# Part of the weight loads moved to a second DMA queue at the start of a hybrid encoder block on eight cores

**Profiler page.** One profiled execution on the slowest core, in us unless ns is written; L12 is line 12 of the kernel. 1 busy time (PEld: TensorE's weight loads), 2 busy tenths in 40 slices (PEclk: granted clock), 3 DMA queues, 4 the chain that ended last, 5 costly groups with the idle time before them and its releaser, 6 DMA issues.

```text
span 235.8 us, 2988 instructions; the slowest of 8 cores (232.8 to 235.8 us)
## 1 busy us (share of the span) xinstructions
PE 204.4 (87%) x1319; PEld 117.0 (50%) x1319; DVE 29.7 (13%) x65; ACT 33.6 (14%) x83; POOL 7.7 (3%) x24
## 2 busy tenths in 40 slices
PE   3989999999999999998669599998769879777772
PEld 1468955887453363332122156554445446556551
DVE  0520044013300200001230210000000000000003
ACT  3401401001611222110000101411111111200001
POOL 1100124000000000000000000000000000000000
PEclk9999999999999999999956959888888888888886
DMA  7999999999999999999999999999999999999951
GB/s 207 303 303 347 325 322 347 350 333 331 339 353 331 350 334 336 325 328 342 353 336 334 350 349 336 335 342 339 342 350 345 340 327 357 329 342 309 323 157 44
DMA packets 7518, 75.74 MB, mean 321 GB/s; under 512 B 849, under 2 KB 1105, under 8 KB 2385
## 3 DMA queue, kind: packets, MB, share of 16 engines
q1 hardware_dynamic: 7424, 75.42, 95.4%
q10 hardware_dynamic: 82, 0.14, 0.2%
HBM read 75.30 MB, written 0.26 MB: 320 GB/s over the span
## 4 chain that ended last, share of the span: by engine, by line
PE 51%; DMA 43%; DVE 3%; SPq 1%; ACT 0%; issue 0%; POOL 0%; DVEq 0%
DMA slots<-in_weights 41%; PE z L534 20%; PE u L588 6%; PE s L597 6%; PE z L547 6%; PE t L579 2%; PE s L641 2%; PE u L616 1%; DMA row_in<-in_row 1%; PE s L748 1%; SPq L241 1%; PE t L609 1%; PE u L710 1%; PE s L624 1%; PE s L668 1%; DVE x_own L494 1%
## 5 line engine op out<-in xcount | busy, mean ns | idle before, releaser
L534 PE MATMUL z<-slots,hT 128*64 128x256 f32 x352 | 49.5, 444 | 7.9 <-DMA slots<-in_weights 7.3
L534 PEld LDWEIGHTS z<-slots,hT 128*64 128x64 f32 x352 | 28.0, 158 | 26.0 <-DMA slots<-in_weights 9.0
L534 PE MATMUL z<-slots,xT 128*64 128x512 f32 (+1 forms) x160 | 32.6, 554 | 0.0
L748 PE MATMUL s<-slots,fT 128*64 128x128 f32 (+1 forms) x176 | 21.9, 376 | 6.6 <-DMA slots<-in_weights 6.6
L748 PEld LDWEIGHTS s<-slots,fT 128*64 128x64 f32 x176 | 13.9, 154 | 13.2 <-issue 7.3
L534 PEld LDWEIGHTS z<-slots,xT 128*64 128x64 f32 x160 | 10.9, 137 | 17.3 <-issue 16.1
L588 PE MATMUL u<-memT,slots 128*128 128x256 f32 x64 | 14.2, 381 | 0.0
L597 PE MATMUL s<-slots,memT 128*128 128x512 f32 x32 | 14.2, 595 | 0.0
L547 PE MATMUL z<-slots,xT 128*128 128x256 f32 x48 | 13.3, 444 | 0.8 <-DVE xT L383 0.8
L588 PEld LDWEIGHTS u<-memT,slots 128*128 128x128 f32 x64 | 12.0, 190 | 2.4 <-issue 0.8
L297 ACT ACTIVATE z_rows<-z,x_rstd 128x256 f32<-128x256 f32 x11 | 5.2, 474 | 54.2 <-PE z L534 47.2
(11 more groups left out here) (142 smaller groups left out, 127.3 us busy)
## 6 DMA issues: line engine op xcount, KB each, us to landing
slots<-in_weights SPq DMA_DIRECT2D x28, 2048.0 KB, 38.2
slots<-in_weights SPq DMA_DIRECT2D x11, 1024.0 KB, 42.9
slots<-in_weights SPq DMA_DIRECT2D x4, 512.0 KB, 29.9
mem_rows<-in_mem SPq DMA_DIRECT2D x1, 1024.0 KB, 17.9
slots<-in_weights SPq DMA_DIRECT2D x3, 256.0 KB, 25.6
x_in_rows<-in_x SPq DMA_DIRECT2D x1, 560.0 KB, 4.2
map_w<-in_w_map SPq DMA_DIRECT2D x1, 256.0 KB, 25.0
slots<-in_weights SPq DMA_DIRECT2D x2, 128.0 KB, 19.2
```

Source lines behind the costliest of these rows:

```text
L534: ins = pe.matmul(dst[CHUNK * b:CHUNK * b + CHUNK, :], rows, w[:, at + size * b:at + size * b + size], start=first, stop=last)
L748: ins = pe.matmul(down_bank(lo, hi)[CHUNK * b:CHUNK * b + CHUNK, :], fT[:, j, :], w[:, at + apart * b:at + apart * b + hi - lo], start=(j ...
```

**Old kernel.**

| what | value |
|---|---|
| median of three runs | 236.8 us |
| profiled execution, its own time | 237.64 us |
| its span, slowest core (all cores 232.8 to 235.8) | 235.8 us |
| PE busy | 204.4 us (87%) |
| ACT busy | 33.6 us (14%) |
| DVE busy | 29.7 us (13%) |
| bytes moved by DMA | 75.74 MB, mean 321 GB/s |
| chain that ended last | PE 51%, DMA 43% |
| 2 MB weight loads | 28, median 38.2 us from issue to landing |

**Task.**

```python
def reference(x, mem, ...):            # x (1, 512, 1024), mem (1, 256, 1024), float32
    h = rms_norm(x, norm_mix_pre)
    qa, ka, va, qx, pin, gl = split(h @ w_in)          # one combined projection
    gates = sigmoid(gl)                                # three gates of 1024 columns
    ya = window_attention(qa, ka, va, rel_bias, sinks) @ w_branch_a
    mk, mv = split(rms_norm(mem, norm_mem) @ w_mem_kv)
    yx = memory_attention(qx, mk, mv) @ w_branch_x
    yp = multiscale_pool(pin, w_pool_map, pool_scale) @ w_branch_p
    merged = gates[0] * ya + gates[1] * yx + gates[2] * yp
    x = x + rms_norm(merged @ w_out, norm_mix_post)
    h = rms_norm(x, norm_ffn_pre)
    f = (silu(h @ w_ffn_gate) * (h @ w_ffn_up)) @ w_ffn_down      # D_FF = 2816
    return x + rms_norm(f, norm_ffn_post)
```

**Patch.** The four pairs of pieces 6-7, 8-9, 10-11 and 12-13 are no longer issued by SP. ACT issues them on its own DMA queue, directly after row and before its first computation. SP issues all the other loads, in the same order and with the same waits. Destinations, sizes, semaphores and TensorE's waits stay as they were.

```diff
--- before.py
+++ after.py
@@ -54,6 +54,8 @@
 RUNS = [(p, 1) for p in range(PAIRED[0])]
 RUNS += [(p, GROUP) for p in PAIRED[::GROUP]]
 RUNS += [(p, 1) for p in range(RUNS[-1][0] + GROUP, WHOLE)]
+
+BY_ACT = (6, 8, 10, 12)
 ARRIVAL = {}
 for first, n in RUNS:
     rounds = 1 + sum(f % SLOTS == first % SLOTS for f, _ in RUNS if f < first)
@@ -229,6 +231,8 @@
 
             sp.dma_start(x_in_rows[:, :], x).then_inc(x_in, 16)
             for first, n in RUNS:
+                if first in BY_ACT:
+                    continue
                 load_run(first, n)
                 if first <= 2 < first + n:
                     sp.dma_start(mem_rows[:, :, :], mem.rearrange("(p m) d -> p m d", m=MT)).then_inc(mem_in, 16)
@@ -297,6 +301,9 @@
                 act.activation(rows_of(name)[:, 0:cols], z_of(name)[:, 0:cols], ACT.Copy, scale=scale).then_inc(z_copied, 1)
 
             act.dma_start(row_in[:, :].rearrange("o (a b) -> o a b", a=16), row.rearrange("o (a b) -> o a b", a=16)).then_inc(row_read, 16)
+            for first in BY_ACT:
+                rows = weights[P * first:P * (first + GROUP), :].rearrange("(p n) c -> p (n c)", n=GROUP)
+                act.dma_start(slots[:, first:first + GROUP, :].rearrange("p n c -> p (n c)"), rows).then_inc(slot_in[first], 16)
 
             act.wait_ge(x_in, 16)
             mean_square(x_square[:, :], x_rows[:, :], stats["x_ms"][:, 0:1]).then_inc(x_squared, 1)
```

**Outcome.** The edit cost 3.3% of the run time.

The changed kernel takes 244.9 us at the median of four executions (lowest 243.9), the kernel before 236.9 us in the same comparison: ratio 1.0331, 95% interval 1.0296 to 1.0366. That is about 8 us slower (8.0 us by the medians, 7.8 us by the ratio); the prediction said 242 us, in a range of 236 to 248.

The account below looks back on a forecast made before the run. The prediction took the kernel to be bound by its loads, with the DMA engines busy 99 to 100% from 40 to 100 us. It summed 236.8 + 3.5 (DMA idle) + 3 (clock) - 1 (opening) to about 242 us, range 236 to 248.

Parts of the forecast that it names:

- the gain in the opening: At the kernel's start, DMA share 0.69: the change can fill it, at most 1.5 us, summed as 1 us gained.
- the idle of the DMA: Where pieces 28 and 29 need slots: 3.5 us idle from the lag, plus an estimated 3 us from the clock.
- the lag at piece 4: Early in the kernel: piece 4 lands at about 52 us, TensorE used it at 32.9 us, so falls back some 19 us.
- the clock's part: In TensorE's new gaps: the granted clock falls to 0.5 to 0.6, as after earlier gaps, adding an estimated 3 us.
- the slack of the ring: Pieces 0 to 13 used at about 78.5 us, pieces 28 and 29 issued by about 94 us: slack 15.5 us.
- Two queues share about evenly: In the first loads: pieces 4 and 5 land near the end of 16.3 MB, at about 52 us.
- what the lag exceeds it by goes to the end one for one: At the slots for 28 and 29: a 19 us lag idles the DMA 3.5 us, all reaching the end.
- The second queue itself as the cause: Rival set up for the experiments: the second queue or ACT's 2.8 us of issuing costs the time; no chance given.
- The premise that TensorE was never idle before about 100 us: In the kernel before, until about 100 us: TensorE is never idle and runs behind the loads; only then meets them.
- the doubt: Early loads get over half the engines or the clock holds; lag under 15 us, time 236 us; within 2%: chance 0.45.

**Why the prediction was right, and which terms were off.**

The main cause: with four pairs of later pieces loaded beside the first ones, pieces 4 and 5 are there only at 55.5 us, TensorE runs 24.5 us late from then on, the ring's slots come free too late for the loads that follow, and the DMA, which bounds this kernel, idles for 8.0 us (mean share of the cores 0.80 instead of 1.00 from 80 to 120 us). That accounts for the about 8 us by which the kernel became slower (236.9 to 244.9 us at the median). The direction and this chain were forecast, with 242 us. The sum was short: about 5.5 us for 8.0. Of the 2.5 us that it lacked, 1.0 is the gain in the opening, which did not come, and 1.5 are in the idle of the DMA, summed as 3.5 and 3 us and measured as 8.0 us. Within these 1.5 us larger errors partly cancel, which is luck: the lag at piece 4 was 3.7 us larger than forecast, the clock's part 1.2 us smaller and the slack of the ring 1.6 us larger; 0.6 us remain.

- *The opening, the first us in which the DMA is not full, gains about 1 us.* This step failed. In the first 10 us the eight cores moved 225 GB/s on average before and 224.5 after: the loads on a second queue did not fill the opening. By the Trainium skill, "DMA: Bandwidth & Descriptors", section "Issuing engines are not separate DMA queues", loads issued by several engines end up on the same 16 DMA engines and save only time of issuing; the trace agrees, with 332 to 337 GB/s on the eight cores from 10 to 40 us on two queues and 330 to 336 GB/s on one.
- *Two queues share about evenly, so piece 4 comes at 52 us and TensorE falls back by 19 us.* Undersized: it came at 55.5 us (54.2 to 56.0 us on the eight cores), and the lag at that step was 22.7 us. They share evenly in packets, not in bytes: from 10 to 20 us ACT's queue had 151 packets and 2.21 MB, SP's 148 packets and 1.08 MB. That pieces 0 and 1 therefore come late (TensorE waited for them until 16.8 and 25.8 us) costs little by itself; pieces 4 and 5 come behind nearly all of ACT's bytes either way. The 3.5 us beyond the estimate lie mostly in the bytes: by 55.5 us the core had moved 17.3 MB (311 GB/s on average), 1.0 MB more than the 16.3 MB counted, which at 340 GB/s is about 3 us; so some of the loads that stand behind pieces 4 and 5 went ahead of their end, and why was not isolated.
- *The clock falls in the gaps and adds 3 us.* The fall came, to a granted clock of 0.51 from 25 to 30 us (the lower of its two levels, 1.2 of 2.4 GHz), but from piece 4 on it added only 1.8 us (3.68 us instead of 1.87 for the first matmuls after the last gap). The lag was 24.5 us in all, where 22 us had been summed.
- *The ring has a slack of 15.5 us, and what the lag exceeds it by goes to the end one for one.* The slack is the time from the use of pieces 0 to 13 to the moment at which the loads of pieces 28 and 29 want those slots. Right in kind, and nearly in size. Pieces 0 to 13 were used at 76.9 us in the kernel before, not 78.5, so against the estimated 94 us the slack is 17.1 us; 24.5 less 17.1 makes 7.4 us, and the DMA idled 8.0 us. Only the wait of pieces 28 and 29 had been counted; the engines also stood still ahead of 26 and 27, which wait for piece 11 (until 91.7 us). With only two of the pairs issued early, TensorE was 11.1 us late and the time was unchanged (237.7 against 237.6 us): the slack is real. With 10.3 us of TensorE's work taken out ahead of the use of piece 13, the changed kernel took 239.2 us; with as much taken out behind it, 245.3 us; and the kernel before gained nothing from the first cut (237.5 us). So it is the ring, and not TensorE's work, that carries the lag to the end.
- *The second queue itself as the cause* was the strongest rival that the runs put to the test, and falls: the same order of arrival on SP's queue alone took 244.6 us, and the four loads on ACT's queue issued behind the first pieces took 239.2 us. The 1.8 us that remain there (237.4 us for the kernel before on that chip) have another cause, in the trace: a gap of 6.0 us in TensorE, after which its clock was granted at 0.81 instead of 1.00, so that TensorE set the end.

The premise that TensorE was never idle before about 100 us in the kernel before was not quite so (3.6 us of the first 5, 0.8 us near 13 us), which changes no term. The forecast put the chance of slower by over 2% at 0.52, little more than even; the doubt was whether the first loads would get more than half of the engines or the clock would hold. Neither came: SP's queue had 34% of the engines' time from 10 to 20 us and 46% from 20 to 30 us, and the clock fell.

**What to carry to other kernels.**

In this kernel, which is bound by loads that go through a ring of buffers, the order in which they landed mattered and the queue did not. In one like it, look up, for each load, when its slot must be free and when the consumer frees it now; here a delay of the consumer within that slack cost nothing (11.1 us), and one beyond it idled the DMA for about the excess (24.5 us late, 17.1 us of slack, 8.0 us idle). Loads that were wanted later, issued at the start on a second queue, took the engines away from those that were wanted first, the more so at first as their packets were twice as long. The opening, where the DMA was not full, was not filled by a second queue (225 and 224.5 GB/s).

**What was not expected of the hardware.**

Two queues got about equally many packets through the DMA engines (151 to 148), so the one with packets of twice the length moved twice the bytes (2.21 to 1.08 MB in 10 us). And one wait of 6.0 us in TensorE, at 38 us, was followed, in the kernel whose ACT issues the four loads later, by a granted clock of 0.81 for all of 60 to 100 us with TensorE busy nearly throughout, on all eight cores, where the kernel before, without that gap, had 1.00; in the changed kernel, with more gaps, the clock was back at 1.00 from 60 us on. Why the one came back and the other did not stays open.
